# DMA transposes for the activations, samples spread over both passes, and a new DMA rate in the list schedule, in a two-layer HGRN2 / gMLP step

### What does this kernel compute?

```python
# layer 0, HGRN2
q, f_logit, i_in, gate = jnp.split(x @ w_in, 4, axis=-1)
q = silu(q); log_f = log(lb + (1 - lb) * sigmoid(f_logit)); v = i_in
o, s_new = hgrn2_recurrence(q, log_f, v, s0)      # S_t = diag(f_t) S_{t-1} + (1-f_t) v_t^T; o_t = S_t^T q_t
o = o * rsqrt(mean(o**2) + eps) * gnorm * silu(gate)
x = layer_norm(ALPHA * x + o @ w_out)
# layer 1, chunked gMLP, chunks of 128
u, v = jnp.split(gelu(proj[..., :2 * E_B]), 2, axis=-1);  z = proj[..., 2 * E_B:]
v = layer_norm(v)
x = layer_norm(ALPHA * x + (u * (tril(W_s) @ v + b) * silu(z)) @ w_out)
```

### What does the change do?

Four things change. `transposes`, which fills `XT` for layer 1 in both passes and for layer 0 of the second pass (25 tiles in all), issues one DMA transpose from SyncE in place of eight TensorE transposes and two copies. The first loads of x, in f32, stay on TensorE. The samples are worked at the odd heads in the first pass and at the even heads in the second. The sample rows of x come after all prompt rows at the start, and the second head's weights wait for the first four tiles of x; the reload of the LayerNorm constants waits likewise for the middle of head 4. In the scheduler's costs the DMA rate goes from 200 to 280 GB/s, a VectorE operation of `v_tile` from 0.4 to 0.65 us, and a DMA transpose counts as four times its bytes.

```diff
-    DMABW = 200.0e3
+    DMABW = 280.0e3
...
+    def dmat(self, out, in_, src, dst, nbytes):
+        op = self.rec("sp", [lambda eng: eng.dma_start_transpose(out=out, in_=in_)], (src,), (dst,), 0.15, None, True)
+        op.nbytes = 4 * nbytes
+        op.sbuf = dst
+        if dst.lastdma is not None:
+            op.deps.add(dst.lastdma)
+        dst.lastdma = op.i
         return op
...
-        def lnload(l):
-            S.dma("sp", LNG[:], lng[l, 0, :].partition_broadcast(128), LNG, True, 524288)
-            S.dma("sp", LNB[:], lnb[l, 0, :].partition_broadcast(128), LNB, True, 524288)
+        def lnload(l, after=None):
+            S.dma("sp", LNG[:], lng[l, 0, :].partition_broadcast(128), LNG, True, 524288, after=after)
+            S.dma("sp", LNB[:], lnb[l, 0, :].partition_broadcast(128), LNB, True, 524288, after=after)
...
         def transposes(j, stg, which):
             rows = 128 if j < 8 else 64
-            b = bank(True)
-            bb = lambda: b.v().bitcast(BF16)
-            T([lambda t, kc=kc: t.transpose(bb()[:, kc * 128:kc * 128 + rows], stg[0:rows, kc * 128:(kc + 1) * 128], identB[0:rows, 0:rows])
-               for kc in range(8)], (stg, identB), (b,), 0.48)
             xb = XT[j] if j < 8 else XTS
-            A(lambda a: a.activation(out=xb[:, 0:4, :], in_=bb()[:, 0:512].rearrange("p (a b) -> p a b", b=128)[:, :, 0:rows], func=AF.Copy),
-              (b,), (xb,), c_act(rows * 4))
-            V(lambda v: v.tensor_copy(out=xb[:, 4:8, :], in_=bb()[:, 512:1024].rearrange("p (a b) -> p a b", b=128)[:, :, 0:rows]),
-              (b,), (xb,), c_dve(rows * 4))
-
-        def wia_load(h):
+            S.dmat(xb[:], stg[0:rows, :], stg, xb, 262144)
+
+        def wia_load(h, after=None):
             for hf in range(2):
                 w = WH[(h % 2) * 2 + hf]
...
-                      w, True, 1 << 20, early=300)
+                      w, True, 1 << 20, early=300, after=after)
...
         def l0_sample(h):
             N = 64
-            k = h % 2
+            k = (h // 2) % 2
...
                 V(lambda v, nb=nb: v.tensor_scalar(out=vg[nb][0:rows, :], in0=vg[nb][0:rows, :], scalar1=st[0:rows, 24:25], scalar2=st[0:rows, 26:27],
-                                                   op0=ALU.subtract, op1=ALU.mult), (vg[nb], st), (vg[nb],), 0.4, port=True)
+                                                   op0=ALU.subtract, op1=ALU.mult), (vg[nb], st), (vg[nb],), 0.65, port=True)
...
                 for j in range(1, 4):
                     x_first(j, j * 128, XSF[j])
+                mark = len(S.ops) - 1
+                wia_load(1, after=mark)
+                for j in range(4, 8):
+                    x_first(j, j * 128, XSF[j % 4])
                 x_first(8, 0, XSF[0])
-                wia_load(1)
-                for j in range(4, 8):
-                    x_first(j, j * 128, XSF[(j + 1) % 4])
...
-                if h // 8 == sbi:
+                if h % 2 != sbi:
                     l0_sample(h)
...
-                    lnload(0)
+                    lnload(0, mark)
```

More of the change, by code:

```diff
@@ L159, in dma @@
         sbuf.lastdma = op.i
+        return op
+    def dmat(self, out, in_, src, dst, nbytes):
[5 more added lines that the diff above has]
+        dst.lastdma = op.i
         return op
```

### Where does the old version spend its time?

One profiled execution on the slowest core, in us unless ns is written; L12 is line 12 of the kernel. 1 busy time (PEld: TensorE's weight loads), 2 busy tenths in 40 slices (PEclk: granted clock), 3 DMA queues, 4 the chain that ended last, 5 costly groups with the idle time before them and its releaser, 6 DMA issues.

```text
span 1447.5 us, 25232 instructions; the slowest of 8 cores (1419.9 to 1447.5 us)
## 1 busy us (share of the span) xinstructions
PE 1313.5 (91%) x9592; PEld 710.2 (49%) x9592; DVE 901.2 (62%) x1932; ACT 918.5 (63%) x1543; POOL 577.2 (40%) x700
## 2 busy tenths in 40 slices
PE   6898887889979989997999999998988998999997
PEld 3555454545534434443455655555554443444443
DVE  1688775546757434752676666767786733476467
ACT  1899898879952434642149999999993244465310
POOL 3257554423330416563003444545463051677400
PEclk9999888889989999998999999999999999999999
DMA  8488585433322863097234556465544195319211
GB/s 197 124 151 156 129 160 104 92 55 59 60 59 73 108 97 59 11 159 121 74 102 90 92 92 93 91 148 150 119 122 126 58 130 88 60 30 132 44 54 70
DMA packets 61254, 142.58 MB, mean 98 GB/s; under 512 B 5584, under 2 KB 32208, under 8 KB 61136
## 3 DMA queue, kind: packets, MB, share of 16 engines
q0 software_dynamic: 41072, 78.80, 36.9%
q1 hardware_dynamic: 20064, 62.16, 13.9%
HBM read 192.73 MB, written 27.00 MB: 152 GB/s over the span
## 4 chain that ended last, share of the span: by engine, by line
PE 44%; ACT 31%; DVE 9%; DMA 9%; POOL 4%; issue 3%; SPq 0%; DVEq 0%; ACTq 0%; POOLq 0%
PE PS L326 43%; DMA WBIG<-wv 6%; ACT L617 3%; ACT ARENA L617 3%; ACT L612 3%; DMA WH<-wuz 2%; ACT PS L646 2%; DVE ARENA L640 2%; POOL ARENA L844 2%; ACT ARENA L612 2%; ACT ARENA L614 2%; ACT ARENA L702 2%; ACT ARENA L616 1%; ACT PS L650 1%; ACT ARENA L656 1%
## 5 line engine op out<-in xcount | busy, mean ns | idle before, releaser
L326 PE MATMUL PS<-XT,WH 128*128 128x512 bf16 x2560 | 600.3, 389 | 15.4 <-DMA WH<-wuz 10.5
L326 PEld LDWEIGHTS PS<-XT,WH 128*128 128x128 bf16 x2560 | 247.1, 100 | 306.9 <-issue 49.5
L326 PE MATMUL PS<-WBIG,OT 128*128 128x512 bf16 x1024 | 228.5, 383 | 4.0 <-POOL OT L706 3.3
L326 PEld LDWEIGHTS PS<-WBIG,OT 128*128 128x128 bf16 x1024 | 99.8, 99 | 123.5 <-issue 9.5
L326 PE MATMUL PS<-WBIG,XT 128*128 128x512 bf16 x512 | 119.5, 389 | 9.8 <-DMA WBIG<-wv 9.8
L326 PE MATMUL PS<-WH,XT 128*128 128x128 bf16 x2048 | 126.9, 221 | 0.7 <-DVE SCO L666 0.7
L326 PE MATMUL PS<-ARENA 128*128 128x128 bf16 (+4 forms) x1360 | 114.7, 214 | 12.3 <-DVE ARENA L651 3.8
L326 PEld LDWEIGHTS PS<-WH,XT 128*128 128x128 bf16 x2048 | 118.7, 99 | 6.1 <-issue 2.1
L706 POOL TENSOR_TENSOR OT<-ARENA 128x512 bf16<-128x512 f32 x64 | 81.2, 1270 | 96.8 <-DVE ARENA L704 96.8
L770 DVE BATCH_NORM_STATS2 ARENA<-ARENA 128x6 f32<-128x512 f32 (+1 forms) x136 | 93.8, 690 | 41.6 <-ACT ARENA L838 38.5
L813 DVE SCALAR_TENSOR_TENSOR ARENA<-ARENA,PS 128x512 f32<-128x512 f32 (+1 forms) x80 | 46.4, 592 | 108.7 <-ACT ARENA L812 108.7
(11 more groups left out here) (162 smaller groups left out, 2250.2 us busy)
## 6 DMA issues: line engine op xcount, KB each, us to landing
WH<-wia POOLq DMA_DIRECT2D x64, 512.0 KB, 8.6
ARENA<-s SPq DMA_DIRECT2D x32, 512.0 KB, 5.9
sso<-ARENA SPq DMA_DIRECT2D x32, 512.0 KB, 4.3
WH<-wuz POOLq DMA_DIRECT2D x32, 512.0 KB, 9.0
ARENA<-xp SPq DMA_DIRECT2D x24, 512.0 KB, 3.5
WBIG<-woa POOLq DMA_DIRECT2D x16, 512.0 KB, 8.0
WBIG<-wv POOLq DMA_DIRECT2D x16, 512.0 KB, 26.4
WBIG<-wob POOLq DMA_DIRECT2D x16, 512.0 KB, 15.9
```

The lines of the kernel that those rows point to most:

```text
L326: return lambda t: t.matmul(out(), lhsT=lhsT, rhs=rhs, start=start, stop=stop, skip_group_check=True)
```

### What were the times without the change?

| what | value |
|---|---|
| time, median of 3 runs | 1448.02 us (1445.81 to 1459.31) |
| profiled execution, its time | 1448.55 us |
| its span (slowest core) | 1447.5 us; the cores 1419.9 to 1447.5 us |
| TensorE (PE) busy | 1313.5 us, 91% |
| ScalarE (ACT) busy | 918.5 us, 63% |
| VectorE (DVE) busy | 901.2 us, 62% |
| GpSimd (POOL) busy | 577.2 us, 40% |
| granted TensorE clock, mean of the slowest core | 0.959 |
| moved by DMA | 142.58 MB, mean 98 GB/s |

### What happened to the run time?

Faster: a run takes 1.7% less time than it did.

The kernel takes 1419.64 us after the change (median of 4 runs, 1418.03 to 1421.59) and 1446.91 us before it (4 runs): ratio 0.9828, 95% interval 0.9809 to 0.9847. The profiled execution took 1418.31 us, its slowest core 1417.2 us at a mean granted clock of 0.966.

What follows compares the result with a forecast made beforehand. The prediction took waits alternating between ScalarE and TensorE to bound layer 0, and TensorE the output projection. Its terms, 11 + 10 + 3 - 5 = 19 us gained, gave about 1429 us, range 1400 to 1475.

Steps and rivals of the forecast that it cites:

- the 10 us counted for moving the samples: Layer 0 of both passes: spreading the samples evens out ScalarE's load and fills TensorE's waits, 10 us gained.
- 11 us less TensorE work on the path: Output-projection stages: 200 TensorE transposes at 62 ns each go, all on the path, counted as minus 11 us.
- 5 for late transposes: Ends of projection stages: last transposes fall into the weight load behind, 5 us lost for three such places.
- The strongest way to the other side: Three stage ends: slow, queued DMA transposes stop TensorE some 15 us each, about 1475 us; slower by over 1%: 0.27.
- 3 us were counted for loading the prompt's x ahead of the samples': Kernel start: loading prompt x before the samples takes away part of the 8.4 us wait, minus 3 us.

### Why was the prediction right, and where it was wrong?

**The time was right, in part by luck.** About 1429 us in a range of 1400 to 1475 was forecast, and faster by over 1%; 1419.64 us came, ratio 0.9828. It was right with wrong terms: the 10 us counted for moving the samples had another cause, the scheduler's DMA rate was not in the sum at all, and the transposes would have made the kernel slower without it.

**The main cause was given another reason.** The prediction counted 10 us for working the samples at every other head of both passes (the spread), "from both halves together", because ScalarE is full where the samples are and TensorE waits where they aren't. That step failed. Layer 0 of the first pass ended 40 us earlier (405.5 to 365.1, median of the cores), and most of that needs no sample moved: with everything of the change but the spread the stage still ended 29 us earlier, at 376.8 us. With the samples where they were and only the scheduler's count of their state transfers cut to a quarter, the kernel took 1425.1 us (ratio 0.9866), as with the spread alone (1427), and the stage ended at 384.1 us (384.7 with the spread alone, 386.9 with the new rate alone). The main cause is the order of the instructions. At 200 GB/s the scheduler counted 5 MB or 25 us of DMA for a head with samples, head weights and output weights; in its own count a transfer of this stage stood 14.4 us in the queue in the mean, beside 3.7 with the smaller count and 2.6 after the whole change, and it made an order for late data. On the chip the DMA engines were half idle there (share 0.50 from 200 to 342 us), and what TensorE waited for were VectorE and GpSimd results in its own fixed list.

The spread and the higher rate each shorten the counted queue. With the rate in place the spread was worth 7.6 us in the whole: 12 in layer 0 of the first pass and 9 in the projection of the second, less 11 in layer 0 of the second pass. There the samples are spread in the same way, and the stage became longer, so an evener load can't be the whole of what the spread does. Whether the 12 us come from the count or from the load was not run apart.

**The rate was left out of the sum.** The prediction gave no term to the change of 200 to 280 GB/s. Alone it was worth little (ratio 0.9975), but without it the whole change was slower than the kernel before: 1466 us, ratio 1.0135.

**The transposes: the right way, for part of the reason.** 11 us less TensorE work on the path and 5 for late transposes were forecast, a net gain of 6; with TensorE's transposes put back the changed kernel took 1434.0 us, so they are worth 14 (4 to 21 by the interval). By medians of the cores the two projections gave 10 and 5 us of that and the first layer 1 gave 7, and the last layer 1 took 6 back. But it holds only at the new rate: the transposes alone, at the old rate, made the kernel slower, 1480 us (ratio 1.0224). The scheduler then counted 5.2 us for each, and layer 0 of the second pass was put in an order for late weights (360.6 us in the changed kernel at the old rate, 340.1 when a transpose was counted at its own bytes).

**The strongest way to the other side happened once.** The prediction named as its rival that transposes that land late would stop TensorE for some 15 us at three stage ends. Nearly all landed in time: of the 24 that fill `XT` from whole tiles, ns of issue on SyncE (min/median/max) and us from issue to landing:

```profile
L163 SPq DMA_TRANSPOSE XT<-ARENA x24: 1217/1264/11517, 401.0 to 1128.8; - x24
...
DMA to landing us min/median/max: 3.1/3.4/25.7
```

The median of 3.4 us, beside 3.75 us of transfer and 2 us of latency in the scheduler's count, shows that a transpose is not slow. But the last one of each layer 0 projection is issued behind eight loads of wv. In the second pass, GpSimd's issues, SyncE's and TensorE's instructions in order of time (start, us, instruction, idle time before it):

```profile
1118.22 3.08 POOL L149 DMA_DIRECT2D WBIG<-wv  x4 [41.35 <-PE PS L335]
1121.65 2.97 POOL L149 DMA_DIRECT2D WBIG<-wv  x4 [0.35 <-issue]
...
1128.80 9.73 SPq L163 DMA_TRANSPOSE XT<-ARENA  x1
...
1153.60 6.59 PE L335 MATMUL PS<-XT,WH 128*128 128x512 bf16 x23 [16.81 <-DMA XT<-ARENA]
```

Its issue took 9.73 us and it landed 24.6 us after it began; TensorE stood 16.81 us (11.7 to 16.8 on the eight cores), at a granted clock of 0.80 over the 42 us around. The last layer 1 became 15.6 us longer (281.9 to 297.5, median of the cores). This wait is not the whole of it: with TensorE's transposes put back the wait is gone, TensorE waits 10.8 us for the wuz weights in its place, and the stage still takes 291.6 us. So the late transpose explains about 6 us; the rest stays open. In the first pass the same transpose took 25.7 us, but TensorE had other products until it waited for wv, 10.9 us.

**The start was mis-sized.** 3 us were counted for loading the prompt's x ahead of the samples'. Alone the new start gave nothing (1446.1 and 1450.4 us), and the wait for x after the change is 13.4 us, not less than the 8.4 before. It gains only together with the new rate: the first head ends at 78 us before, at 79 with the new start alone, at 76.5 with the new rate alone and at 66 with both and no spread. So of the 40 us in layer 0 of the first pass the rate alone gives 19, the start and the transposes added to it 10, and the spread added to these 12.

### What carries over to other kernels?

Where a list scheduler fixes the order, its model of a resource is part of the kernel: look in the trace for a stretch in which no engine is full and the resource that the model calls full is half idle, and change the model's count there before moving any work. A change of the work and a change of the model are to be tried apart and together; here the spread, the rate and the transposes gave -20, -4 and +33 us alone, and the whole change gave -27. Moving work from an engine to the DMA queue costs time where that queue is full: look at what is issued just ahead of the last transfer that the next stage needs.

### What did the runs show of the hardware?

- A DMA transpose of 128 x 1024 bf16 (256 KB) took 1.2 us to issue and 3.1 us or more to land. The 25 of them raised the packets under 512 B from 5584 to 31472, 1036 each, and the hardware queue's share of the 16 engines from 13.9 to 17.3% of the span: (0.173 x 1417.2 - 0.139 x 1447.5) / 25 = 1.8 us of all 16 engines each, an estimate that puts the whole growth down to them. From the page before:

```profile
DMA packets 61254, 142.58 MB, mean 98 GB/s; under 512 B 5584, under 2 KB 32208, under 8 KB 61136
...
q1 hardware_dynamic: 20064, 62.16, 13.9%
```

- Behind eight weight loads of 512 KB the same transpose took 24.6 and 25.7 us to land and 9.7 and 11.5 us to issue, with the DMA share at 1.02 and the granted clock at 0.80 in the second pass (window of the kernel after; busy us of TensorE, its weight loads, VectorE, ScalarE and GpSimd with their instructions, then granted clock, DMA share and GB/s):

```profile
1118.00:1160.00 42.00, 25.19 (x166) 12.09 (x165) 10.64 (x17) 8.51 (x19) 10.07 (x14) 0.80 1.02 144
```

- The Trainium skill, "DMA: Bandwidth & Descriptors", section "Queues, rings and completion order", says that each DMA engine takes turns between its queues, a packet at a time. No run here took the late transpose apart. If a packet of the trace is what the section calls one, which no run shows, that would make a transpose, 1036 / 16 = 65 small packets on an engine, let about as many weight packets pass, each 0.357 x 1417.2 x 16 / 41072 = 0.20 us of an engine by the software queue's share of the span and its packets: an estimate of 13 us, in the direction of what the trace shows and about half of it.
- A load of ScalarE's function table took 1283 ns every time. The Trainium skill, "ScalarE: Activation LUTs", section "What ACT_TABLE_LOAD costs", has the same number and adds a drain of about 1380 ns to each switch. The trace does not show the drain: over the 199 loads of the kernel after on its slowest core, the instruction before one ended a median of 18 ns ahead of it, and the one behind it began 12 ns after it.
